# 28 unused 128x128 products on TensorE ahead of the x transposes of a hybrid decoder step

**Profile.** How to read it: one execution, slowest core, us unless ns; L and a number is a source line. 1 busy time by engine, 2 the same in 40 slices (tenths; PEclk the granted TensorE clock), 3 DMA queues, 4 the chain that set the end, 5 groups by cost and what they waited for, 6 DMA issues and landing times.

```text
span 1542.7 us, 23953 instructions
## 1 busy us (share of the span) xinstructions
PE 1472.7 (95%) x8820; PEld 724.0 (47%) x8820; DVE 518.8 (34%) x1128; ACT 248.8 (16%) x533; POOL 138.6 (9%) x247
## 2 busy tenths in 40 slices
PE   6999999999999999999999999999999999999997
PEld 5666766676888673333333333333333333332323
DVE  1196875523643332222222222212122222221213
ACT  3123554201011121110110100110011011011002
POOL 5200441320221200000000000000000000000000
PEclk9999999999999999999999999999999999999999
DMA  9544554564114568999999999999999999999993
GB/s 268 200 164 163 159 163 144 185 172 141 57 44 155 183 263 341 406 417 417 419 418 416 418 419 417 416 418 419 416 418 420 417 418 418 416 417 419 417 415 149
DMA packets 113485, 483.70 MB, mean 314 GB/s; under 512 B 16037, under 2 KB 20749, under 8 KB 80648
## 3 DMA queue, kind: packets, MB, share of 16 engines
q1 hardware_dynamic: 97744, 450.58, 73.2%
q0 software_dynamic: 9664, 27.24, 6.1%
q10 hardware_dynamic: 6016, 5.07, 1.1%
HBM read 478.86 MB, written 4.08 MB: 313 GB/s over the span
## 4 chain that ended last, share of the span: by engine, by line
PE 61%; DMA 17%; SPq 15%; DVE 4%; issue 2%; ACT 1%; ACTq 0%; DVEq 0%
PE bank L1102 56%; DMA arena<-in_w_gate_up_dram 13%; SPq L497 7%; SPq L480 6%; PE bank L1105 4%; DMA arena<-in_w_down_dram 3%; SPq L486 1%; DVE arena L2088 1%; DVE arena L2080 0%; DMA arena<-in_x_sample_dram 0%; DVE arena L2555 0%; ACT arena L752 0%; DVE arena L2290 0%; DVE arena L2010 0%; DVE top L2009 0%
## 5 line engine op out<-in xcount | busy, mean ns | idle before, releaser
L1102 PE MATMUL bank<-arena 128*64 128x512 f32 (+11 forms) x7570 | 1345.9, 455 | 50.9 <-DMA arena<-in_w_gate_up_dram 27.3
L1102 PEld LDWEIGHTS bank<-arena 128*64 128x64 f32 (+7 forms) x7570 | 614.2, 150 | 688.8 <-issue 511.2
L2509 DVE TENSOR_TENSOR arena<-arena,bank 128x528 f32<-128x528 f32 x128 | 81.5, 698 | 328.4 <-PE bank L1102 328.4
L1105 PEld LDWEIGHTS bank<-ident,arena 128*128 128x128 f32 (+6 forms) x760 | 83.8, 140 | 109.9 <-issue 92.7
L1105 PE MATMUL bank<-ident,arena 128*128 128x128 f32 (+6 forms) x760 | 122.7, 283 | 11.1 <-POOLq L588 5.9
L1056 ACT ACTIVATE arena<-bank 128x512 f32<-128x512 f32 x33 | 19.7, 597 | 594.2 <-PE bank L1102 594.1
L2495 DVE TENSOR_SCALAR arena<-bank 128x512 f32<-128x512 f32 x32 | 22.1, 692 | 198.3 <-PE bank L1102 198.3
L2490 DVE COPY arena<-bank 128x264 f32<-128x264 f32 x32 | 13.9, 433 | 163.8 <-PE bank L1105 163.8
L1073 ACT ACTIVATE arena<-bank 128x512 f32<-128x512 f32 x32 | 19.1, 597 | 199.0 <-PE bank L1102 199.0
L642 POOL DMA_DIRECT2D arena<-in_cache_k_dram x64 | 34.5, 540 | 51.3 <-issue 50.1
L1102 PE MATMUL bank<-arena,ones 1*64 1x512 f32 (+2 forms) x262 | 35.6, 604 | 0.0
(11 more groups left out here) (334 smaller groups left out, 591.8 us busy)
## 6 DMA issues: line engine op xcount, KB each, us to landing
arena<-in_w_gate_up_dram SPq DMA_DIRECT2D x256, 1024.0 KB, 19.8
arena<-in_w_down_dram SPq DMA_DIRECT2D x128, 1024.0 KB, 23.4
arena<-in_w_in_dram SPq DMA_DIRECT2D x12, 2048.0 KB, 9.3
arena<-in_cache_k_dram POOLq DMA_DIRECT2D x64, 128.0 KB, 2.3
arena<-in_cache_v_dram POOLq DMA_DIRECT2D x40, 128.0 KB, 3.0
arena<-in_w_mem_kv_dram SPq DMA_DIRECT2D x2, 2048.0 KB, 8.2
arena<-in_cache_mem_k_dram POOLq DMA_DIRECT2D x8, 512.0 KB, 6.4
arena<-in_w_branch_dram SPq DMA_DIRECT2D x2, 2048.0 KB, 9.3
```

The costliest lines, as they stand in the source:

```text
L1102: return pe.matmul(out, lhsT, rhs, start=start, stop=stop, **kw)
L1105: return pe.transpose(out, in_, ident[0:m, 0:m])
L2509: ve.tensor_tensor(at, at, both(SPREAD_AT[c]), ALU.add).then_inc(S("y_added"), 1)
```

**Starting point.**

- median of 3 runs: 1544.27 us (1544.12 to 1544.43)
- profiled execution: 1544.28 us, span 1542.7 us, granted clock 0.994
- TensorE busy: 1472.7 us (95%)
- VectorE busy: 518.8 us (34%)
- ScalarE busy: 248.8 us (16%)
- TensorE's longest waits: 6.8 us for line 1952, 5.9 us for line 588, 27.3 us in all (46 waits) for w_gate_up
- chain that ended last, by engine: PE 61%, DMA 17%, SPq 15%, DVE 4%

**Task.**

```python
def rms_norm(x, g):
    xf = x.astype(F32)
    y = xf * lax.rsqrt(jnp.mean(xf * xf, axis=-1, keepdims=True) + EPS)
    return (y * g.astype(F32)).astype(x.dtype)

def in_proj(x, norm_g, w_in):
    h = rms_norm(x, norm_g)
    cuts = [int(c) for c in np.cumsum(SPLITS)[:-1]]
    return jnp.split(h @ w_in, cuts, axis=-1)

def mem_kv(mem, norm_g, w_kv):
    B, M = mem.shape[:2]
    kv = rms_norm(mem, norm_g) @ w_kv
    mk, mv = jnp.split(kv, 2, axis=-1)
    return heads(mk, MEM_HEADS, MEM_DH), heads(mv, MEM_HEADS, MEM_DH)
```

**Patch.** After its first transpose TensorE computes 28 products of the identity and a matrix of ones into bank 0, which nothing reads. The first product of x overwrites bank 0. `P` is 128; both operands are written by GpSimd before `ident_ready`.

```diff
+            def keep_busy(at, n):
+
+                for _ in range(n):
+                    mm(bank[at][:, 0:P], ident[:, :], ones[:, :])
+
             pe.wait_ge(S("ident_ready"), 1)
             pe.wait_ge(S("svec_loaded"), 64)
             tr(bank[7][:, 0:72], svec[0:72, :], 72).then_inc(S("sv_ps"), 1)
+            keep_busy(0, 28)
             pe.wait_ge(*after("x_diag", 3))
             pe.wait_ge(*after("sv_ready", 1))
```

**Effect.** Run time stayed within half a per cent, down by 0.35%.

The kernel with the 28 products took 1539.72 us, against 1544.93 us for the kernel before (medians of 16 timings each). The ratio is 0.9965, with a 95% interval of 0.9957 to 0.9972; by that ratio it is 5.4 us less (4.3 to 6.6). The profiled execution took 1538.65 us, its span is 1537.0 us against 1542.7.

What follows compares the result with a forecast made beforehand. One chain (x_diag wait, x transposes, memory transposes, ScalarE's copies) was taken to set the pace up to the projections at 32.2 us. Projections 5.3 us earlier, less half a microsecond for downstream waits, gave 1539.5 us, range 1538.2 to 1544.0.

Steps and rivals of the forecast that it cites:

- The reading of the clock: x transposes before: wide passes at 0.30 us against 0.13 later taken as TensorE's lower clock level, 1.2 against 2.4 GHz.
- The products: In the x_diag wait, from 6.24 us: 12 passes take 3 us, 44 take 5.7, ending near 15.0 us.
- The rival in which the products leave the clock low: In the x_diag wait: 56 x 0.30 = 16.8 us, ending at 23.0, 10 us late, 1554 us; slower had chance 0.10.
- The x transposes: After x_diag: 8 x (4 x 0.13 + 2 x 0.15) = 6.6 us instead of 13.4, ending near 21.6 us.
- ScalarE as the last limit: Before the projections: ScalarE issues loads until 23.10 us, then copies until 26.9, so projections begin near 26.9 us.
- the copy: ScalarE's copies ahead of the projections: eight of 0.47 us each, ending at 26.9 us.
- To the end: From the projections to the kernel's end: nearly all of the 5.3 us gained should arrive, giving 1539.5 us.
- The half: Downstream of the projections: half a microsecond taken off the gain for waits.

**Why the prediction was right, and which of its terms were off.**

**The cause.** The change is faster because TensorE enters the x transposes at its higher clock level. The first clock record of the kernel before is the rise to 1.00 at 29.41 us, behind the x transposes; with the change it is at 9.48 us, ahead of them. From the first x pass to the first projection the kernel took 19.19 us before and 12.32 after; the start moved from 13.01 to 13.97 us; the projections start 5.91 us earlier, and the time fell by 5.4 us (4.3 to 6.6). Three runs carry this. With 14 products of 8 columns in the same wait TensorE idled only 0.8 us, but the clock rose only at 31.29 us, the x passes stayed slow and the time was that of before (ratio 1.0002). With 14 products of 128 columns the profiled execution lost the clock again at 14.91 us; its trace records a granted clock of 0.50 there (1.2 GHz), and its x passes from 16 to 24 us have the same means as in the kernel before, 461 and 367 ns. With the same 28 products put behind the wait the transposes ran as fast as with the change (11.38 us), but the products cost 9.2 us on the path and nothing was gained (1.000).

**The reading of the clock.** The prediction took the slow x passes for the lower clock level although the profile's granted clock read 1.00. That was right, and it was read from durations alone: 0.30 us a pass against 0.13 for the same form later. The printed 1.00 was no measurement, as the trace has no clock record before 29.41 us. The Trainium skill's page "TensorE: Matmul & The Clock Gate" (Part 1, What's actually happening) says that the low clock is the default and that activity releases it. The traces agree in that each one's first clock record is a rise that comes after dense wide passes; but 13 us of x transposes without an idle gap did not bring it in the kernel before. The same page of the Trainium skill (Seeing it yourself) warns that recorded clock events have been seen to be unreliable. No run here bears that out: in the kernel before, the memory passes start 0.213 us apart up to the record at 29.41 us and 0.112 apart behind it, and in the kernel after the products change pace in the same way at its record, 9.48 us.

**The products.** It was forecast that 12 passes would take 3 us and 44 further ones 5.7, from 6.24 us, so that x would start at 15.0 us. It started at 13.97. The products began at 6.02 us, and both rates were better than those taken: passes start 0.213 us apart until the clock rises (0.25 was taken) and 0.112 apart behind it (0.13). That the clock would rise some 3 us into the products came true in the profiled execution (3.5 us), but this was in part luck: with 14 wide products it took 5.5 us, and with the 28 behind the wait 5.7. The rival in which the products leave the clock low, 56 x 0.30 = 16.8 us and a time of 1554 us, took its rate from x transposes with narrow passes among them; at 0.213 the products would have ended near 18.0 us, 5 us past the wait instead of 10.

**The x transposes.** Forecast were 6.6 us, 0.13 us for a wide pass and 0.15 for a narrow one; from 13.97 us to the last hT copy at 21.62 it is 7.65. The rate of 0.13 came from a row of wide passes alone and does not hold where wide and narrow ones alternate: wide passes in a row start 0.112 us apart, but where a narrow one comes in the steps are 0.13 to 0.21. A block of six takes 0.955 us, where 0.82 was forecast. That this and the products' error cancel, so that the stage ended at 21.6 us as forecast, is luck.

**ScalarE as the last limit.** The prediction let the projections wait for ScalarE, which issues loads until 23.10 us, and put their start at 26.9. They start at 26.29. The limit is there, since the first memT copy starts at 23.21 us, but it costs only about 0.4 us: with 56 products, where ScalarE is free in time, the same stage takes 4.29 us instead of 4.67. Mis-sized was the copy: eight back to back took 3.02 us, 0.38 each, as each starts 0.36 us after the one before it, which has not ended by then. The forecast put 0.47, the length of a single copy.

**To the end.** The forecast was 1539.5 us, a shift of 5.3 us less half a microsecond for waits downstream, from a median of 1544.27; the shift at the projections was 5.91 and the time 1539.72, against 1544.93 for the kernel before. So 4.8 us were forecast and 5.4 came out; that the two times agree to 0.2 us is in part luck. The half was not shown to be what it was taken for. Over the whole span TensorE waits 0.9 us longer for expert weights (28.0 and 4.5 us for the two kinds instead of 27.3 and 4.3), yet the expert loop does not lose by it: the shift is 5.1 us at its first product and 5.7 at the end. The two traces drift apart and together by a microsecond or two where the granted clock dips in one and not in the other, as at 500 us, where the same 80 passes took 20.89 us at a clock of 0.83 after and 19.29 at 1.00 before.

**What to carry to other kernels.**

Work that nothing reads can pay when it stands in an idle wait of TensorE ahead of a stage that would run at the low clock; it must be the dense kind that raised the clock in a row of the same trace, and reach up to the real work. With too little, the clock may rise only as the products end, with a gap behind them (14 products: 1537 or 1543 us, by the execution), and each pass past the end of the wait is on the path (56 products: 6.25 us more of them, 5.88 us later). Judge the clock by the duration of one form at two places; a 1.00 printed ahead of a trace's first clock record says nothing.

**What the runs showed of the hardware that was not expected.**

How long dense wide products ran before the clock rose was not the same in each execution: 3.5 us with 28 and with 56 products in the wait, 5.5 us with 14, and 5.7 us with the 28 behind the wait.

With 14 products the clock fell again: TensorE idled 0.87 us at 12 us, and the record falls to 0.50 at 14.91 us, while TensorE was busy again. It then stayed at 0.50 through 9 us of x transposes without any wait, and came back only in the memory transposes, at 28.57 us. With the change, the same x transposes ran without a break at the higher level once it had been reached ahead of them. What decides between these two courses was not settled; that the short gap is the cause was not shown. Nor is it known whether the change loses the clock in some of its executions: its 16 timings run from 1536.3 to 1543.7 us, and one was traced.
